# First modulation vectors by blocks of columns on TensorE, and a low-rank stage with buffers for every result

## The chip, the cores and the metric

The kernel runs on one core of a Trainium2 chip (trn2). The metric is the device time of one execution in microseconds (us). A core has a tensor engine (TensorE, PE in the profile; its weight loads are PEld), a vector engine (VectorE, DVE), a scalar engine (ScalarE, ACT), GpSimd (POOL) and a sync engine (SyncE, SP), which here does nothing but issue DMAs. Every engine works through its own instructions in order, and they meet by semaphores.

## The reference

Two residual layers on 256 positions of width 2048, all in float32. The part that this change touches is the start of the first layer:

```python
mod_all = jnp.einsum('bd,lde->lbe', jax.nn.silu(c), ada_w) + ada_b[:, None, :]   # six vectors of 2048 for each of two layers
shift1, scale1, gate1, shift2, scale2, gate2 = jnp.split(mod_all[i], 6, axis=-1)
h = rmsnorm(x) * (1 + scale1) + shift1
dx = h_prev - h                                   # h_prev is h shifted by one position
xr, xw, xk, xv, xa, xg = (h + dx * mu[i] for i in range(6))
r, k, v = xr @ w_rkv[0], xk @ w_rkv[1], xv @ w_rkv[2]
w = w0 + tanh(xw @ w1) @ w2                       # rank 96; the decay comes from it by a sigmoid
a = sigmoid(a0 + (xa @ a1) @ a2)                  # rank 96
g = sigmoid(xg @ g1) @ g2                         # rank 256
```

Then come the RWKV scan over 32 heads ("the mixing"), its output projection, a SwiGLU block, and a second layer with sparse attention and another SwiGLU block. `silu(c)` is one vector, so each of the 12 modulation vectors is a product of a vector with a 2048 x 2048 matrix of 16 MB.

## The kernel before, in words

The kernel is a list of blocks. Between blocks all engines meet at a barrier. Block 1 is `prologue` (L1232), block 2 `modulate_first` (L1421), block 3 `together` (L1437) with three `Linear` phases for r, k and v, block 4 `loras` (L1467), block 5 `rwkv` (L1571), and block 6 everything after it.

**Prologue.** SyncE loads `c`, the small tables, `x`, and then the first two vectors' matrices (shift1 and scale1) as 32 loads of 1 MB into a ring of six slots. A load holds, for each partition p, row 16p+k of one matrix, 2048 columns (L1262). VectorE multiplies each by one column of `sc` (silu of c) and adds it to `ada_acc` (L1370, L1373). After 16 loads TensorE sums `ada_acc` over the partitions: 16 matmuls with 128 columns of `ada_acc` as the stationary operand and a column of ones as the moving one (`ada_sum`, L1208 to L1216), so each has one moving column. A float32 matmul shows as two MATMUL and two LDWEIGHTS records. Meanwhile TensorE turns `x` around (L1397), the squares are added on VectorE (L1357) and summed by two matmuls (L1402), and VectorE normalizes `x` into `hpad`. Nothing of `hpad` can be modulated before the second vector is done, since each vector is complete only at its 16th load.

**Modulation and first Linear.** Block 2 modulates 16 tiles of `hpad`. In block 3 the first `Linear` has `prepare=Mixed`: ScalarE and VectorE build the 16 tiles of `xr` (L173, L179, L185, L202) between the splits of the first four weight units. A weight unit is 512 KB; `split_hi` (ScalarE, L1150) and `split_lo` (VectorE, L1155) round it into a high and a low half, and TensorE multiplies both with 512 and 256 columns (L1167, L1168), 8 pairs of matmuls for each unit.

**Later modulation vectors** are made beside the Linears, one row block per load, and `ada_sum` is called ten times in all.

**Low-rank stage** (`loras`). TensorE does three inner products (L1541) for w, g and a, then 24 outer groups (L1559, L1562), first 8 for w, then 8 for a, then 8 for g. ScalarE moves each group out of PSUM into one of two staging buffers `stg` (L1510, L1514), and GpSimd stores that buffer to memory (L1526). ScalarE writes a buffer again only when its last store has landed (L1507).

**rwkv** loads r, k, v, w, a for two tiles from memory (`tiles`, L1651 to L1655) once all stores have landed (L1673), prepares them, and starts with `stage_M(0)`.

Of the kernel before, what the change touches and what calls it, by code (L numbers as in the profile page):

```python
# [12 lines left out]
P = 128  # L13
# [41 lines left out]
PROLOGUE_ONLY = ("c_loaded", "rows_loaded", "x_loaded", "set", "ident", "blk", "mask_step", "masks", "sig_c", "silu_c", "x_even",  # L55
                 "x_odd", "rows_turned", "x_turned", "pv", "one_more")
# [227 lines left out]
class AddGated(Evac):  # L284
# [11 lines left out]
    def dve_start(self, dve):  # L296
        if self.squares:
            self.p.nc.vector.memset(self.p.sqacc[:], 0.0).then_inc(self.p.s("sums_zeroed"), 1)
            dve.wait_ge(self.p.s("sums_zeroed"), self.q0 // 8)
        self.p.mod_wait(dve, self.gate)  # L300

    def act(self, act, i, g, used):
        self.small_out(act, i, g, used)
        if not self.squares:
            return
        p = self.p
        act.wait_ge(p.s("x_added"), i * 2 + (self.g0 + g + 1))
        act.wait_ge(p.s("square_added"), i * 2 + (self.q0 + g))
        p.nc.scalar.activation(p.tmp[:], p.x[:, bass.ds(i * 4 + 2 * g, 2), :], ACT.Square).then_inc(p.s("squared"), 1)  # L309

    def dve(self, dve, i, g, used):
# [8 lines left out]
        if self.squares:  # L320
            dve.wait_ge(p.s("squared"), i * 2 + (self.q0 + g + 1))
            dve.wait_ge(p.s("square_added"), i * 2 + (self.q0 + g))
# [65 lines left out]
class Linear:  # L388
# [5 lines left out]
    def __init__(self, prog, phase, n, following, act_src, prepare=None, evac=None, ada=(), kt=UK, first_loaded=RAW, beside=(),  # L394
                 ready=None):
        p = self.p = prog
        self.phase, self.n, self.following, self.act_src, self.prepare, self.evac = phase, n, following, act_src, prepare, evac
# [51 lines left out]
    def scalar(self, act):  # L449
# [13 lines left out]
        if prepare:  # L463
            for k in range(KT - 2, KT):
                prepare.high(act, k)

# [25 lines left out]
    def vector(self, dve):  # L492
# [17 lines left out]
        if prepare:  # L510
            for k in range(KT - 2, KT):
                prepare.low(dve, k)
        for lo, hi, a in self.stretches:
# [33 lines left out]
    def tensor(self, pe):  # L547
# [31 lines left out]
    def pool(self, pool):  # L579
        self.evac.pool(pool)  # L580

# [374 lines left out]

class Program:
    def __init__(self, nc, ctx, ins, out):
        self.nc, self.ctx, self.i, self.out = nc, ctx, ins, out
        self.sems = {}  # L960
        self.split_units = 0
# [6 lines left out]
        self.squares_at = [8, 16, 24, 32, 40]  # L968
        self.squares = 8
# [7 lines left out]
        self.rows_done = None  # L977
        self.mods = {}
        self.layout()

    def s(self, name):
# [3 lines left out]
        return self.sems[name]  # L985

# [4 lines left out]
    def layout(self):  # L991
# [21 lines left out]
        self.ada_ring, _ = place("ada_ring", [P, 2, D])  # L1013
        self.ada_acc, o_acc = place("ada_acc", [P, D])
# [16 lines left out]
        self.cst, _ = place("cst", [P, 4])  # L1031
        self.rstd, _ = place("rstd", [P, T])
# [13 lines left out]
        self.lhid = v("lhid", [P, 4, T], o_act2)  # L1046
# [11 lines left out]
        self.sqfirst = v("sqfirst", [P, 2, T], o_split)  # L1058
# [15 lines left out]

        for j in range(2):
            b = {}
# [4 lines left out]
            for n in ("A", "DX2", "DX4", "D8B", "VK"):  # L1081
                b[n] = rw(f"{n}{j}", [P, 2, NC, HD])
            for n in ("Dd", "W"):
                b[n] = rw(f"{n}{j}", [P, NC, HD])
            b["in"] = rw(f"in{j}", [P, 5, T])
# [146 lines left out]
    def prologue(self, first):  # L1232
        nc, s, ps, I = self.nc, self.s, self.ps, self.i
        rows = [(0, 96, I["a_mu"][0].rearrange("m (k c) -> (m k) c", c=P))]
        for n, name in enumerate(("a_w0", "a_a0", "a_k_k", "a_k_a", "a_r_k", "a_ln_w", "a_ln_b", "final_norm")):
            a = I[name]
            if name == "a_r_k":
                a = a[0].rearrange("(k h) c -> k (h c)", h=2)
            elif name == "final_norm":
                a = a.rearrange("(k c) -> k c", c=P)  # L1240
            else:
                a = a[0].rearrange("(k c) -> k c", c=P)
            rows.append((1, (16 * n, 16 * n + 16), a))
        for layer in range(2):
            rows.append((2 + layer, 96, I["ada_b"][layer].rearrange("(k c) -> k c", c=P)))
        rows.append((4, (0, 4), I["b_kv_norm"][0].rearrange("(k c) -> k c", c=P)))
        rows.append((4, (4, 5), I["b_kidx_norm"]))
        tables = [(0, 96, PV_MU), (1, 128, PV_W0), (2, 96, PV_ADA), (3, 96, PV_ADA + 96), (4, 5, PV_KVN)]

        self.norms += 1  # L1250
        with nc.Block() as block:
            @block.sync
            def _(sp):
                sp.dma_start(self.sc[:], I["c"].rearrange("b (p k) -> p (b k)", k=KT)).then_inc(s("c_loaded"), 16)
                for t, r, a in rows:
                    r0, r1 = (0, r) if isinstance(r, int) else r
                    sp.dma_start(self.prow[r0:r1, t, :], a).then_inc(s("rows_loaded"), 16)
                sp.dma_start(self.xin[:], I["x"][0].rearrange("(a p) d -> p a d", p=P)).then_inc(s("x_loaded"), 16)
                for a in range(32):
                    if a >= 6:  # L1260
                        sp.wait_ge(s("ada_added"), a - 5)
                    sp.dma_start(self.first_ring[a % 6], self.ada_rows(a)).then_inc(s(f"first_loaded{a % 6}"), 16)  # L1262
                self.load_first(sp, first)

            @block.gpsimd
            def _(pool):
                self.arm(pool, LINEAR_ARMED)
                for t, v in ((self.ident, 0.0), (self.ones, 1.0), (self.blk, 0.0)):
                    nc.gpsimd.memset(t[:], v).then_inc(s("set"), 1)
                for n, v in enumerate((RMS_EPS, GN_EPS, 8 * 0.6931471805599453, 0.0)):  # L1270
                    nc.gpsimd.memset(self.cst[:, n:n + 1], v).then_inc(s("set"), 1)
                pool.wait_ge(s("set"), 7)
                nc.gpsimd.affine_select(out=self.ident[:], in_=self.ident[:], compare_op=ALU.not_equal, fill=1.0, base=0,
                                        pattern=[[-1, P]], channel_multiplier=1).then_inc(s("ident"), 1)
                pool.wait_ge(s("ident"), 1)
                for h in range(2):
                    nc.gpsimd.memset(self.blk[h * HD:(h + 1) * HD, h * HD:(h + 1) * HD], 1.0).then_inc(s("blk"), 1)
                    pool.wait_ge(s("blk"), h + 1)
                steps = [0]

                def select(out, in_, op, base, pattern, cm):
                    nc.gpsimd.affine_select(out=out, in_=in_, compare_op=op, fill=0.0, base=base, pattern=pattern,
                                            channel_multiplier=cm).then_inc(s("mask_step"), 1)
                    steps[0] += 1
                    pool.wait_ge(s("mask_step"), steps[0])

                def within(t, n):

                    v = t[:].rearrange("p (b q) -> p b q", q=n)
                    select(v, v, ALU.is_ge, 0, [[-n, P // n], [0, n]], 1)  # L1290
# [1035 lines left out]
```

## Time and profile before

| | |
|---|---|
| median of 3 runs | 2964.02 us (2958.07 to 2967.55) |
| profiled execution | 2968.07 us |
| its span, first to last instruction | 2966.5 us |
| mean granted TensorE clock | 0.946 of full |
| PE busy | 2695.2 us (91%) |
| DVE busy | 2008.4 us (68%) |
| ACT busy | 1320.7 us (45%) |
| mean DMA rate | 216 GB/s |

The span is cut by stages: the prologue and the modulation end at 142.3 us, where the first dense matmul starts; the three Linears end at 425.3 us; the low-rank stage and the loads of the mixing end at 537.1 us, where the first matmul of the mixing's `stage_M` starts. PEclk is the granted clock: 1.00 is 2.4 GHz and 0.50 is 1.2 GHz. "idle before <-" names what ended an engine's idle time.

### The profile page before, as it was taken

The page shows a single profiled execution, that of the slowest core. Times are in us where ns is not written, and L with a number is a line of the kernel's source. Part 1 is how long each engine was busy: PE and PEld are TensorE (multiplying, and loading weights), DVE is VectorE, ACT ScalarE, POOL GpSimd, SP SyncE. Part 2 cuts the span into 40 slices and gives each one's busy share as a digit, 9 for nine tenths or more (in the row PEclk, how much of TensorE's full clock was granted, in tenths as well). Part 3 has the DMA queues.
Part 4 walks back from the last instruction along what each step waited for, and adds up shares of the span by engine and source line. Part 5 has one row for each costly group of instructions (what it writes and reads, how often), then busy time and mean ns, then how long its engine had stood idle before and what let it go on. Part 6 is the DMA issues. An engine that isn't in the chain of part 4 may idle for free.

```text
span 2966.5 us, 55090 instructions
## 1 busy us (share of the span) xinstructions
PE 2695.2 (91%) x20605; PEld 2348.1 (79%) x20605; DVE 2008.4 (68%) x2597; ACT 1320.7 (45%) x2010; POOL 44.5 (2%) x88
## 2 busy tenths in 40 slices
PE   1299997699989899999999979989989999999998
PEld 1288875688878788888888868878778888888887
DVE  6778850688867777777777787654767755555556
ACT  1155542344444555444444444435445544444444
POOL 1000002000000000000000000000000000000000
PEclk6599998899999999999999999999989999999999
DMA  7669845434428678878788786832657866665653
GB/s 301 254 227 310 303 142 173 165 125 143 145 84 281 213 263 282 294 243 281 255 286 271 243 281 226 269 115 78 228 168 270 283 202 186 192 188 189 189 170 116
DMA packets 472655, 639.96 MB, mean 216 GB/s; under 512 B 21909, under 2 KB 427834, under 8 KB 451770
## 3 DMA queue, kind: packets, MB, share of 16 engines
q1 hardware_dynamic: 468666, 625.31, 63.2%
q0 software_dynamic: 3840, 12.59, 1.1%
q8 instruction: 103, 1.69, 0.2%
q14 instruction: 46, 0.38, 0.0%
HBM read 623.14 MB, written 14.68 MB: 215 GB/s over the span
## 4 chain that ended last, share of the span: by engine, by line
PE 62%; DVE 5%; ACT 2%; issue 1%; DVEq 0%; ACTq 0%
PE ps L1167 39%; PE ps L1168 20%; DVE wlo L1155 1%; PE ps L1214 1%; PE ps L862 1%; PE ps L853 1%; DVE nt L132 1%; ACT whi L1150 1%; DVE act L145 1%; DVE ada_acc L1200 1%; PE ps L889 0%; PE ps L1411 0%; DVE gsum L99 0%; DVE nt L930 0%; DVE x L317 0%
## 5 line engine op out<-in xcount | busy, mean ns | idle before, releaser
L1167 PE MATMUL ps<-act,whi 128*128 128x512 f32 x3808 | 1355.0, 401 | 40.6 <-DVE act L202 17.8
L1155 DVE TENSOR_TENSOR wlo<-raw,whi 128x1024 fp32r<-128x1024 f32 (+1 forms) x768 | 901.8, 1192 | 504.0 <-ACT whi L1150 501.4
L1168 PE MATMUL ps<-act,wlo 128*128 128x256 f32 x3808 | 1071.9, 281 | 0.0
L1150 ACT ACTIVATE whi<-raw 128x1024 fp32r<-128x1024 f32 (+1 forms) x768 | 774.8, 1030 | 666.0 <-PE ps L1168 663.9
L1167 PEld LDWEIGHTS ps<-act,whi 128*128 128x128 f32 x3808 | 724.4, 190 | 220.6 <-DVE wlo L1155 25.0
L1167 PE MATMUL ps<-hid,whi 128*128 128x512 f32 x2176 | 776.6, 399 | 11.9 <-DVE wlo L1155 9.0
L1168 PEld LDWEIGHTS ps<-act,wlo 128*128 128x128 f32 x3808 | 727.4, 191 | 0.0
L1168 PE MATMUL ps<-hid,wlo 128*128 128x256 f32 x2176 | 616.3, 283 | 0.0
L1167 PEld LDWEIGHTS ps<-hid,whi 128*128 128x128 f32 x2176 | 413.4, 190 | 113.3 <-DVE wlo L1155 11.2
L1168 PEld LDWEIGHTS ps<-hid,wlo 128*128 128x128 f32 x2176 | 412.7, 190 | 0.0
L1200 DVE SCALAR_TENSOR_TENSOR ada_acc<-ada_ring,sc,ada_acc 128x2048 f32<-128x2048 f32 x128 | 300.3, 2346 | 0.3
L1214 PE MATMUL ps<-ones,ada_acc 128*128 128x1 f32 x320 | 47.1, 281 | 80.3 <-DVE ada_acc L1373 80.3
L94 ACT ACTIVATE small<-ps 128x512 f32<-128x512 f32 x176 | 102.2, 580 | 34.9 <-PE ps L1168 34.9
L1214 PEld LDWEIGHTS ps<-ones,ada_acc 128*128 128x128 f32 x320 | 47.1, 237 | 81.5 <-DVE ada_acc L1373 81.1
L343 ACT ACTIVATE hid<-hf 128x512 f32 (+1 forms) x44 | 27.8, 632 | 158.1 <-DVE hf L357 158.1
L1637 DVE SCALAR_TENSOR_TENSOR ada_acc<-ada_ring,sc,ada_acc 128x512 f32<-128x512 f32 x112 | 79.3, 744 | 0.5 <-DMA ada_ring<-in_ada_w 0.5
L1837 DVE TENSOR_TENSOR_SCAN Ls<-carry,in 128x256 f32<-128x256 f32 x16 | 10.5, 680 | 89.1 <-DMA in<-scr 89.1
L309 ACT ACTIVATE tmp<-x 128x512 f32 (+1 forms) x32 | 20.2, 632 | 113.4 <-DVE x L317 113.4
L317 DVE SCALAR_TENSOR_TENSOR x<-gsum,mod,x 128x256 f32 (+1 forms) x128 | 56.4, 482 | 12.4 <-DVE gsum L99 11.6
L360 DVE TENSOR_TENSOR hid<-hf,hid 128x512 f32 (+1 forms) x44 | 30.5, 693 | 44.0 <-ACT hid L343 44.0
L340 ACT ACTIVATE sig<-sgt 128x512 f32<-128x512 f32 x44 | 27.8, 632 | 68.3 <-DVE sgt L99 68.1
L1690 ACT ACTIVATE DX<-ps 128x512 f32<-128x512 f32 x64 | 36.8, 591 | 46.7 <-PE ps L2025 46.6
(273 smaller groups left out, 2313.5 us busy)
## 6 DMA issues: line engine op xcount, KB each, us to landing
raw<-in_f_w SPq DMA_DIRECT2D x480, 512.0 KB, 4.5
ada_ring<-in_ada_w SPq DMA_DIRECT2D x172, 1024.0 KB, 7.3
raw<-in_a_w_rkv SPq DMA_DIRECT2D x96, 512.0 KB, 5.2
raw<-in_b_w_in SPq DMA_DIRECT2D x56, 512.0 KB, 3.9
raw<-in_f_w SPq DMA_DIRECT2D x64, 384.0 KB, 4.0
first_ring<-in_ada_w SPq DMA_DIRECT2D x20, 1024.0 KB, 6.4
raw<-in_a_w_o SPq DMA_DIRECT2D x32, 512.0 KB, 4.7
raw<-in_b_w_o SPq DMA_DIRECT2D x32, 512.0 KB, 5.6
```

The lines of the kernel that those rows point to most:

```text
L94: p.nc.scalar.activation(self.small[:, g], p.ps[:, 2 * g:2 * g + 2, T:2 * T], ACT.Copy).then_inc(p.s(f"small_out{g}"), 1)
L132: p.nc.vector.scalar_tensor_tensor(p.nt[:, k % 4, :], p.x[:, k, :], p.mod[:, at:at + 1], p.rstd[:], MUL, MUL).then_inc(p.s("normed"), 1)
L317: last = p.nc.vector.scalar_tensor_tensor(p.x[:, bass.ds(m, 1), :], p.gsum[:, g, b:b + 1, :], p.mod[:, bass.ds(m + 16 * self.gate, 1)], p. ...
L360: nc.vector.tensor_tensor(p.hid_lo[:, bass.ds(i * 2, 2), :], p.hf[:], p.hid_hi[:, bass.ds(i * 2, 2), :].bitcast(F32), SUB).then_inc(s("hid ...
L1150: self.nc.scalar.activation(self.whi[:, u % SPL, 0:n], self.raw[:, u, 0:n], ACT.Copy).then_inc(self.s("hi_ready"), 1)
L1155: self.nc.vector.tensor_tensor(self.wlo[:, u % SPL, 0:n], self.raw[:, u, 0:n], self.whi[:, u % SPL, 0:n].bitcast(F32), SUB).then_inc(self. ...
L1167: self.nc.tensor.matmul(o, hi[:, kk, c0:c1], src[:, k].rearrange("p a t -> p (a t)"), start=k == 0, stop=False)
L1168: last = self.nc.tensor.matmul(o[:, T:2 * T], lo[:, kk, c0:c1], src[:, k, 0, :], start=False, stop=k == ktotal - 1)
L1200: self.nc.vector.scalar_tensor_tensor(self.ada_acc[:], self.ada_ring[:, j % 2, :], self.sc[:, bass.ds(r * 2 + (a % 16 + j), 1)], self.ada_ ...
L1214: last = self.nc.tensor.matmul(self.ps[:, 7, m:m + 1], self.ada_acc[:, m * P:(m + 1) * P], self.ones[:, 0:1], start=True, stop=True)
L1637: last = nc.vector.scalar_tensor_tensor(acc, row, self.sc[:, n:n + 1], acc, MUL, ADD)
L1690: nc.scalar.activation(dst, src, ACT.Copy, scale=scale).then_inc(s(name), 1)
```

## The change

The prologue becomes a phase `Prologue`, the low-rank stage a phase `Loras` and the mixing a phase `Stage`, so that blocks 1 to 5 are one block. Semaphores that are no longer needed are cleared once, after the mixing.

The first two vectors are no longer made on VectorE. The 32 loads of 1 MB are cut by columns: the vectors are made in four quarters of 512 columns, and in each quarter there are 2 pieces (shift, scale) of 4 loads, each with 4 row blocks of 512 columns. The loads themselves are the stationary operands:

```diff
+    slots = 6
+    bank = (7, 5, 4, 6)
+    units = [(q, piece, kk) for q in range(4) for piece in range(2) for kk in range(4)]
+    last = 2
...
+    def part(self, pe, n):
...
+            nc.tensor.matmul(p.ps[:, self.bank[q], 0:8], p.ones[:], p.zeros[:], start=True, stop=False, skip_group_check=True)
+        pe.wait_ge(s(f"first_loaded{slot}"), 16 * (n // self.slots + 1))
+        for r in range(4):
+            for m in range(4):
+                last = nc.tensor.matmul(p.ps[:, self.bank[q], 4 * piece + m:4 * piece + m + 1],
+                                        p.first_ring[slot][:, r * 512 + m * P:r * 512 + (m + 1) * P], p.sc[:, 4 * kk + r:4 * kk + r + 1],
+                                        start=False, stop=n % 8 == 7 and r == 3, skip_group_check=True)
...
+        for n in range(len(self.units) - self.last):
+            self.part(pe, n)
+            if n in (2, 4):
+                self.squares(pe, range(8) if n == 2 else range(8, KT))
+                if n == 4:
+                    self.after_square(pe, KT - 1)
+                    pe.sem_inc(s("sum_square"), 1)
```

`squares` are 16 matmuls of ones with one squared tile (256 columns), in place of VectorE's sums. SyncE issues a load when the part six before it is done; the first four weight units are loaded ahead of the last two loads, the other four after them. After each quarter, VectorE and ScalarE add the bias, modulate four tiles and mix them:

```diff
+    def quarter_act(self, act, q):
...
+        act.wait_ge(s("mod_ready"), q + 1)
+        for k in (4 * q, 4 * q + 2):
+            nc.scalar.activation(p.hpad[:, k, 1:T + 1], p.hpad[:, k, 1:T + 1], ACT.Identity, scale=p.mod[:, 16 + k:17 + k],
+                                 bias=p.mod[:, k:k + 1]).then_inc(s("first_scalar"), 1)
+        for k in range(4 * q, 4 * q + 4):
...
+            m.m1(act, k, k)
+            if k > 4 * q:
+                m.copy(act, k - 1, (k - 1) % 4)
+        m.copy(act, 4 * q + 3, 3)
```

Three quarters belong to the prologue. The fourth is taken into the first Linear, in which TensorE makes the last two parts ahead of its fourth unit:

```diff
@@ Linear.scalar / Linear.vector, behind the splits of the first four units @@
+        if self.arriving:
+            self.arriving.last_quarter_act(act)
@@ Linear.tensor @@
+                    if self.arriving and g == 0 and q == 3 and starts:
+                        self.arriving.last_quarter_pe(pe)
                     if ready and g == 0 and starts:
                         ready.pe_wait(pe, kt * (q + 1))
```

In the low-rank stage ScalarE writes every outer group straight into a buffer of its own (`lmix[0]` for w, the new `aout` for a, over `ada_ring`, and `lmix[2]` for g). Nothing waits for a store any more but the loads of the mixing. The order of the groups is w and a by turns, g last; they go to eight PSUM banks:

```diff
+    groups = [(q, n + t) for n in range(0, 8, 2) for q in range(2) for t in range(2)] + [(2, n) for n in range(8)]
+    first = 4
...
+    def take(self, act, n):
...
+        act.wait_ge(s("lora_out"), n + 1)
+        o = p.ps[:, self.place(n), :].rearrange("p (m t) -> p m t", m=2)
+        if q == 2:
+            nc.scalar.activation(self.out(q, t), o, ACT.Copy).then_inc(s("lora_taken"), 1)
+            return
@@ rwkv, SyncE @@
-                for g in range(2):
-                    sp.wait_ge(s(f"stored{g}"), 16 * self.cgs_stored)
-                tiles(0)
-                for u in range(2):
-                    ada(0, u)
-                tiles(1)
+            loras.first_stored(sp)
+            tiles(0)
+            tiles(1)
+            loras.sync_rest(sp, (0, 2, 1, 3))
+            loras.all_stored(sp)
+            for u in range(2):
+                ada(0, u)
+            loras.sync_rest(sp, (4, 5, 6, 7))
+            loras.gates_stored(sp)
@@ rwkv, TensorE @@
+            gate = loras.taken_first
+            for n in range(4):
+                loras.product(pe, gate + n)
+            pe.wait_ge(s("lora_taken"), 3 + gate)
+            for j in range(2):
+                prep(0, False, j)
+            for n in range(4, 8):
+                loras.product(pe, gate + n)
+            pe.wait_ge(s("lora_taken"), loras.groups_taken)
             stage_M(0, 0, False)
```

`sync_rest` loads the weight units of the output projection. `rwkv` on ScalarE takes the eight gate groups between the steps that prepare the first tiles. The inner products, the body of the mixing and all that follows keep their instructions.

## Rows read from the trace of the kernel before

**Rows 1.** The page, chain that ended last, by engine: shares of the span.
```profile
PE 62%; DVE 5%; ACT 2%; issue 1%; DVEq 0%; ACTq 0%
```

**Rows 2.** Windows: start:end, length, busy (count) of PE, PEld, DVE, ACT, POOL, PEclk, DMA, GB/s.
```profile
0.00:142.30 142.30, 23.15 (x105) 21.58 (x106) 96.43 (x94) 22.14 (x38) 9.51 (x40) 0.58 0.74 285
142.30:160.60 18.30, 13.67 (x65) 11.26 (x66) 14.02 (x29) 12.99 (x27) 0.00 (x0) 0.90 0.28 88
160.60:432.00 271.40, 265.44 (x1507) 230.96 (x1507) 198.97 (x229) 142.87 (x211) 17.61 (x24) 0.99 0.78 261
425.30:431.20 5.90, 0.00 (x0) 0.00 (x0) 2.36 (x5) 2.29 (x5) 0.72 (x1) 0.83 0.13 44
431.20:462.40 31.20, 30.63 (x128) 23.70 (x128) 7.07 (x16) 7.64 (x17) 0.00 (x0) 0.92 0.32 101
462.40:512.60 50.20, 39.74 (x128) 28.61 (x128) 0.00 (x0) 17.55 (x39) 14.51 (x20) 0.76 0.57 187
512.60:537.10 24.50, 4.15 (x8) 2.25 (x8) 8.12 (x21) 9.38 (x21) 2.90 (x4) 0.61 0.61 207
```

**Rows 3.** Groups by line, 0 to 134 us: busy us, mean ns, idle before.
```profile
L1373 DVE SCALAR_TENSOR_TENSOR ada_acc<-first_ring,sc,ada_acc 128x2048 f32<-128x2048 f32 x19 | 44.7, 2351 | 1.9
...
L1402 PE MATMUL ps<-sqfirst,ones 128*128 128x256 f32 x4 | 2.1, 674 | 11.9 <-DVE sqfirst L1357 11.9
```

**Rows 4.** Timeline, 122 to 158 us: start, us, engine, line, operation, count [idle before].
```profile
122.14 6.99 PE L1214 MATMUL ps<-ones,ada_acc 128*128 128x1 f32 x32 [38.30 <-DVE ada_acc L1373]
...
142.31 0.76 PE L1167 MATMUL ps<-act,whi 128*128 128x512 f32 x1 [13.18 <-DVE act L202]
...
153.86 0.88 DVE L179 SCALAR_TENSOR_TENSOR mixf<-hpad,pv,m 128x256 f32<-128x256 f32 x2
...
156.43 1.09 DVE L202 TENSOR_TENSOR act<-mixf,act 128x256 fp32r<-128x256 f32 x3
...
157.66 0.47 PE L1167 MATMUL ps<-act,whi 128*128 128x512 f32 x1 [0.56 <-DVE act L202]
```

**Rows 5.** Windows of line L1214 alone: busy of PE and PEld, PEclk, DMA, GB/s.
```profile
122.10:129.20 7.10, 6.99 (x32) 6.90 (x32) 0.50 0.29 91
386.60:390.30 3.70, 3.62 (x32) 3.62 (x32) 1.00 0.69 212
```

**Rows 6.** Windows of all of PE: busy (count), PEclk, DMA, GB/s.
```profile
14.80:20.90 6.10, 5.98 (x32) 1.00 1.00 424
22.90:32.70 9.80, 0.00 (x0) 0.50 0.60 251
142.30:145.60 3.30, 3.29 (x10) 0.50 0.52 161
1280.30:1282.40 2.10, 2.10 (x21) 1.00 0.99 393
1282.60:1289.20 6.60, 6.60 (x26) 0.50 0.28 99
```

**Rows 7.** Timeline, 439 to 469 us: the last inner and first outer products.
```profile
439.60 0.48 DVE L241 SCALAR_TENSOR_TENSOR lmix<-hpad,pv,m 128x256 f32<-128x256 f32 x1
...
455.21 7.12 PE L1541 MATMUL ps<-lmix,raw 128*96 128x256 f32 x32 [0.31 <-PE ps L1541]
...
462.63 3.69 PE L1559 MATMUL ps<-lhid,raw 96*128 96x256 f32 x16 [0.30 <-PE ps L1541]
...
465.78 0.73 POOL L1526 DMA_DIRECT2D scr<-tmp  x1 [37.68 <-ACT tmp L1514]
...
468.77 0.84 ACT L1514 ACTIVATE tmp<-ps,pv 128x256 f32<-128x256 f32 x2 [2.57 <-DMA scr<-tmp]
```

**Rows 8.** Timeline, 504 to 547 us: gate products, first stage of the mixing.
```profile
504.85 3.69 PE L1562 MATMUL ps<-lhid,raw 128*128 128x256 f32 x16 [1.43 <-ACT tmp L1510]
...
522.68 0.94 SPq L1655 DMA_DIRECT2D in<-scr  x2
...
537.15 1.97 PE L2025 MATMUL ps<-rho_al,be 64*64 64x128 f32 x16 [3.07 <-DVE be L1827]
...
546.13 0.51 ACT L1700 ACTIVATE q<-in,pv 128x256 f32<-128x256 f32 x1 [2.72 <-DMA in<-scr]
```

More of the change, by code:

```diff
@@ L1031, in layout @@
         self.cst, _ = place("cst", [P, 4])
+        self.zeros, _ = place("zeros", [P, 8])
         self.rstd, _ = place("rstd", [P, T])
@@ new lines, in stage_C @@
+                        both(o, b["VK"][:, 0, c], b["BF"][:, c, 1], start=True, stop=False)
+                        if c:
+                            both(o, b["S"][:], b["rho_al"][q][:, c, 1], start=False, stop=False)
+                        else:
+                            at(pe, i, "W64", j)
+                        if c == 1 and j == 0:
+                            pe.wait_ge(s("mod_ready"), i + (sums0 + 1))
+                        pe.wait_ge(s("R"), i * 8 + (2 * c + j + 1))
+                        go()
@@ new lines, in stage_C @@
+                        last = both(bank(j, 0, col), b["Uu"][:], b["XE"][:, c, 1], start=False, stop=True)
+                        if c == NC - 1:
+                            last.then_inc(s("Yp"), 1)
+                    if c == 0:
+                        pe.wait_ge(s("ada_row"), i * KT + KT)
+                        for m in range(MS):
+                            for h in range(2):
+                                last = nc.tensor.matmul(ps[:, 3, T + m:T + m + 1], self.ada_acc[:, (MS * h + m) * P:(MS * h + m + 1) * P],
+                                                        self.ones[:, 0:1], start=h == 0, stop=h == 1)
+                        last.then_inc(s("ada_summed"), 1)
@@ new lines, in tensor @@
+            gate = loras.taken_first
+            for n in range(4):
+                loras.product(pe, gate + n)
+            pe.wait_ge(s("lora_taken"), 3 + gate)
+            for j in range(2):
+                prep(0, False, j)
+            for n in range(4, 8):
+                loras.product(pe, gate + n)
+            pe.wait_ge(s("lora_taken"), loras.groups_taken)
+            stage_M(0, 0, False)
+            stage_N(0, 0, False, True)
+            stage_C(0, 0, False, True)
+            stage_M(1, 1, True)
@@ new lines, in tensor @@
+            for i in range(1, L - 2, 2):
+                stage_N(i, 1, True, True)
+                stage_C(i, 1, True, True)
+                stage_M(i + 1, 0, True)
+                stage_N(i + 1, 0, True, True)
+                stage_C(i + 1, 0, True, True)
+                stage_M(i + 2, 1, True)
+            stage_N(L - 1, 1, True, False)
+            stage_C(L - 1, 1, True, False)
+            for j in range(2):
+                at(pe, L - 1, "y0", j)
+                mean(L - 1, j)
+            for j in range(2):
+                var(L - 1, j)
@@ L2247, in build @@
         w_o = dict(source=self.unit_sources(I["a_w_o"][0]))
-        self.prologue(rkv[0])
-        if self.stop == 0:
-            return
-        local = [n for n in self.sems if n in PROLOGUE_ONLY or n.startswith("first_loaded")]
-        self.nc.clear_and_free_semaphores([self.sems.pop(n) for n in local])
-        self.modulate_first()
         halves = (self.act, self.hid, self.act)
         mixed = Mixed(self, 0, halves[0])
-        phases, before = [], None
+        arriving = Prologue(self, mixed, rkv[0])
```

1634 lines of the change are left out of this document (843 added, 791 removed).

## The prediction

> **What bounds the kernel now.** I read the chain of waits first: TensorE is 62% of it [rows 1]. So a stage is worth what it holds TensorE's dense work back. The windows by stage show two places where TensorE does little: the 142.3 us ahead of the first dense matmul, where PE is busy 23.15 us and DVE 96.43, and the 111.8 us from the end of the Linears (425.3) to the first matmul of the mixing (537.1), where the clock is down to 0.92, 0.76 and 0.61 [rows 2]. The groups by line show what fills the first: VectorE adds 1 MB every 2.35 us, 19 and 11 times, its pace being nearly that of the loads (the DMA moves 424 GB/s at full share, 1 MB in 2.5 us) [rows 3, 6]. In the timeline the last sum takes 6.99 us from 122.14, and the first Linear starts at 142.31 with gaps for its tiles until the fourth unit at 157.66 [rows 4]. In the low-rank stage ScalarE waits for a store to land before it can empty PSUM (2.57 us at 468.77) [rows 7].
>
> **The parts on TensorE.** Removed: 32 vector steps of 2.35 us, two sums of 6.99, the barrier and the modulation of 16 tiles in one go. Added: 32 parts of 16 matmuls, each with a 128x128 float32 stationary operand and one moving column. This is the form of line L1214, 16 of them too, and its windows price a part: 6.99 us at a clock of 0.50, 3.62 us at 1.00 [rows 5]. The DMA brings a load in 2.5 us, so a part outlasts it at either clock, and TensorE becomes the engine that the loads wait for. Everything hangs on the clock.
>
> What the rows show of it: the sum at 122.14 keeps PE busy 6.99 of 7.1 us, and the clock stays at 0.50 all through (the prologue's other sum is alike). Dense matmuls of 512 and 256 columns from 142.3 have it up after 3.3 us. In the other direction, a sum starting at 1280.3 at clock 1.00 has it for 2.1 us and is at 0.50 from 1282.6; dense work needs until 1289.2 to get it back [rows 5, 6]. So one-column matmuls neither raise the clock nor hold it, however busy the row says PE is. I take 6.99 us for a part; the other end is 3.62.
>
> The Trainium skill has a rule that speaks for the other end: "TensorE: Matmul & The Clock Gate", section "What's actually happening", says that the throttled state is the default and that the engine's being busy releases it. Taken by busy time, the parts would run at 2.4 GHz, and the rival below would be the forecast. The same page, "LDWEIGHTS (loading the stationary operand)", gives columns / 1.2 GHz for a load; by it 32 loads of 128 columns are an estimated 3.4 us for a part at either clock, where the trace shows 6.99 and 3.62: the measurement decides, and the loads go by the clock.
>
> *Start to the first dense unit.* The transposes of `x` end at 20.9 [rows 6] as before. TensorE then does 30 parts in order: 30 x 6.99 = 209.7. Sixteen matmuls of squares lie between them: two such logical matmuls took 2.1 us cold [rows 3], so 16.5. Four opening matmuls of 8 columns at 0.44 (6.99 / 16) and the round trips at the ends of quarters: 3. To be taken off: stretches at the full clock. The clock fell 2 us after the transposes [rows 6], and each batch of squares (256 columns) may raise it for some 4 us that reach into the next part; every us at full clock does two of the slow ones, and the squares then halve. I take off 10; the bounds are 2 and 25. Dense work begins at 20.9 + 209.7 + 16.5 + 3 - 10 = 240. Meanwhile ScalarE and VectorE have made the first 12 tiles and split four units: quarter 2 was summed six parts earlier, 42 us, and each quarter's mixing takes 4 to 6 us, so this hides entirely.
>
> *To the end of the fourth unit.* A unit is 16 records: at full clock 16 x 0.176 = 2.8 us (265.44 us for 1507 records) [rows 2]; the first is slow for 3.3 us (10 records) [rows 6] and then fast for 6: 4.4. Three units: 10.0, to 250. The two last parts start fast, and lose the clock after 2 to 5 us: 3.3 us do 14.5 of the 32 matmuls, 17.5 more at 0.44 are 7.7: 11, to 261. Now a wait that wasn't there: the last quarter's sum, bias, modulation of two tiles on each engine (1.7 us together), and mixing of four tiles. Four tiles of mixing took 153.86 to 157.52, 3.7 us [rows 4], so 6 in all, and TensorE stands idle meanwhile: 267. ScalarE's splits of units 4 to 7 and VectorE's queue behind the quarter, but those units are not due before unit 3 ends. Unit 3 itself starts at the low clock: 4.4, to 271.5. Before, it ended at 157.66 + 2.8 = 160.5 [rows 4]. The term: **+111 us**, bounds +95 and +120.
>
> VectorE's 75 us of adds, its squares, the `modulate_first` block and the barriers fall out of the path and give nothing: all of it lies below TensorE's 240. The loads are slowed to one in 7 us; their pieces of 2 KB for 8 KB cost nothing as long as a load in a ring of six lands in under 42 us. GpSimd's masks, the order of the table copies, the earlier table load, `zeros`, and the renumbered counters are off every path, at zero.
>
> **The low-rank stage.** The first gap goes: no barrier, so TensorE starts the inner products at 425.3 instead of 431.2, unit by unit as `mixed` allows (2.36 us of VectorE's mixing are left then [rows 2], less than the first unit's 3.6). Inner: 32 records at full clock take 7.12 [rows 7], the g product has 64: 7.1 + 14.2 + 7.1 = 28.4, since the clock need not fall (it was at 0.50 in the first 9 us before): 453.7. The mixing of 16 tiles for a runs beside it: its last tile came at 439.6 [rows 7], 15 us ahead of its product. Outer w and a: 16 records, four groups, took 3.69 [rows 7], so 16 groups take 14.8; ScalarE empties one in 0.84, under 0.92, with nothing to wait for: 468.5. The sigmoid's table load now falls inside the inner products. Four gate groups, 1.85 each (16 records are two groups, 3.69 [rows 8]): 7.4, to 475.9. Were the first tiles there? Group 3 leaves PSUM at 458.5, its store lands 3 us after it is issued (465.78 to 468.77 [rows 7]), and from the loads of the first tiles at 522.68 to `stage_M`, with all that prepares it, was 14.5 us [rows 8]. Issued at 462 they allow `stage_M` at 476.5, so TensorE's own work decides. `prep`, four logical matmuls, 2.1; four more gate groups, 7.4: 485.4. With half a us at each of four waits, `stage_M` starts at 487 for 537.1: **-50**. Then the mixing's own start: the second pair of tiles is now loaded right behind the first, where ScalarE used to wait for it until 546.13, ahead of copying a finished product [rows 8], some 3 us; and the clock was low: 2 more. **-55** together, bounds -40 and -62. GpSimd's stores (0.72 each, 24 of them [rows 7]) fit below one each 0.92. The weights of the output projection are asked for later, but not due for 400 us. The loads for the third gate wait on SyncE behind the stores of the gates; they are needed some 8 us after `stage_M` starts, when they have been under way about as long, and I take zero, at most +4 (the one place where a queue could hurt).
>
> **Sum.** Against the profiled execution, 2968.07 us: +111 - 55 = +56, 3024. It lies 4 us above the median of the runs, so 3020.
>
> **Rivals.**
> *The full clock.* The parts run at 2.4 GHz because the engine is busy. Then 30 x 3.62 = 109, squares and the rest 10: dense work at 140; three units 8.4, two parts 7.3, the wait 6, unit 3 2.8: 164.5, +4 in place of +111; with -55 the time is about 2913. For it: at the start of the execution the clock is 1.00 while PE has done nothing, so it is not only dense work that leaves it up; the transposes ran at 1.00. Against it: both cold sums, and the falls inside warm ones. It decides from the first part on: at 3.62 a part the kernel is faster, and the two come out even when a part averages about 5.1 us.
> *Half way.* Squares and semaphore waits let the clock come and go, a part averages 5 to 5.5: 2960 to 2980, no difference to speak of. Against it: only 16 of 500 matmuls have columns enough, and they are over by the fifth part.
> *The low-rank stage gives little.* If its products stay at 1.2 GHz (as 0.76 in the window of the outer ones says they did in part), inner, outer and gates take twice 58 at worst; half of it slow is +29: about 3047. Against: before, each loss of clock there followed a gap of 2 to 6 us, and the gaps go.
>
> **How the numbers follow.** The forecast has 0.83, the full clock 0.08, half way 0.03, the poor low-rank stage 0.06. The forecast's own bounds (95 to 120, -62 to -40) are 2997 to 3044, with the extremes of both terms unlikely together; I give 3000 to 3043, which leaves the full clock out. Within 0.3% is what a measurement of this kernel can't tell from no change: 9 us. Faster by more: 0.10; within: 0.02; slower: 0.88.
>
> **What would show it.** Right: PEclk 0.50 from 25 us to 240 except near the squares; 16 matmuls of a part in 7 us; TensorE's idle time ended by a DMA almost nowhere there; the first dense matmul near 240; a pause of 6 us ahead of the fourth unit. In the low-rank stage, from the last matmul of the third Linear to `stage_M` 62 us, where it was 112, at a clock near 1. Wrong: a part in 3.6 us, or the first dense matmul near 140; or parts that wait for their loads.

## The result, and the profile after

Four executions of the changed kernel gave a median of 3037.92 us (3026.82 to 3047.11), and four of the kernel before on the same chip 2965.78 (2958.07 to 2979.39): a ratio of 1.0237, 95% interval 1.0185 to 1.0288. The change makes the kernel slower. The profiled execution took 3037.87 us, its span 3036.3, at a mean granted clock of 0.933.

The page after: the granted clock in 40 slices of 76 us, the chain that ended last by engine, and the group of the parts. PE is busy for 95% of the span, and the extra time is still there: it is in the slices 0.7, 0.5, 0.5.

```profile
PEclk7558999999898999999999998999989999999999
PE 62%; DVE 4%; ACT 1%; issue 1%; DVEq 0%; ACTq 0%
L981 PE MATMUL ps<-sc,first_ring 128*128 128x1 f32 x640 | 130.6, 341 | 0.1
```

The same stages as in [rows 2], in windows after: to the first dense matmul (226.8), to the end of the fourth weight unit (257.8), to the end of the Linears (520.2), to `stage_M` (581.0), and to the first transposed values (600.3).

```profile
0.00:226.80 226.80, 211.89 (x1038) 206.84 (x1038) 27.47 (x73) 29.29 (x59) 9.55 (x41) 0.59 0.55 187
226.80:257.80 31.00, 25.34 (x130) 23.26 (x131) 7.75 (x15) 7.00 (x13) 0.00 (x0) 0.67 0.06 16
257.80:520.20 262.40, 262.40 (x1506) 230.29 (x1505) 195.54 (x222) 139.72 (x204) 16.89 (x23) 0.99 0.80 268
520.20:581.00 60.80, 58.39 (x266) 47.90 (x265) 19.66 (x47) 37.83 (x83) 17.41 (x24) 1.00 0.54 183
581.00:600.30 19.30, 6.51 (x160) 6.28 (x161) 5.64 (x12) 3.01 (x8) 0.72 (x1) 0.78 1.05 353
```

VectorE's 96.43 us of the first stage are down to 27.47 and TensorE's 23.15 up to 211.89. The low-rank stage takes 60.8 us, where it was 111.8.

The timeline of PE at the start: transposes, then parts (L981) and squares (L993). An L981 group of 32 records is one part.

```profile
14.77 5.50 PE L1012 MATMUL ps<-ident,xin 128*128 128x128 f32 x32 [5.42 <-DMA xin<-in_x]
20.25 9.20 PE L981 MATMUL ps<-sc,ada_ring 128*128 128x1 f32 x64
29.31 6.96 PE L981 MATMUL ps<-sc,first_ring 128*128 128x1 f32 x32
36.14 5.78 PE L993 MATMUL ps<-tmp,ones 128*128 128x256 f32 x16
41.76 9.97 PE L981 MATMUL ps<-sc,first_ring 128*128 128x1 f32 x64
51.59 6.25 PE L993 MATMUL ps<-tmp,ones 128*128 128x256 f32 x16
57.99 3.70 PE L981 MATMUL ps<-sc,first_ring 128*128 128x1 f32 x32
...
80.86 21.47 PE L981 MATMUL ps<-sc,first_ring 128*128 128x1 f32 x100
```

Windows of PE over the same stretch: length, busy (count), granted clock, DMA share, GB/s.

```profile
20.20:25.20 5.00, 5.00 (x48) 1.00 1.05 388
26.00:39.00 13.00, 13.00 (x56) 0.50 0.91 322
40.00:45.00 5.00, 4.94 (x38) 1.00 0.10 37
57.00:62.50 5.50, 5.35 (x45) 1.00 0.00 0
64.00:82.00 18.00, 17.69 (x84) 0.50 0.47 161
82.00:225.00 143.00, 142.39 (x668) 0.50 0.53 177
```

The clock comes up once during the transposes and once within each batch of squares, and falls within the parts that follow. From 64 to 225 us nothing but parts and the opening matmuls of the quarters runs, and it stays at 0.50, with PE busy for 142.39 of the last 143 us. The part at 57.99 took 3.70 us, the one at 29.31 took 6.96: the two prices of [rows 5].

The rule that the Trainium skill gives in "TensorE: Matmul & The Clock Gate", section "What's actually happening", that a busy engine releases the throttle, doesn't hold for this window.

The timeline of PE at the last two parts shows the pause before the fourth unit. Before, that unit began after 0.56 us [rows 4].

```profile
236.72 10.35 PE L981 MATMUL ps<-sc,ada_ring 128*128 128x1 f32 x64
252.73 0.80 PE L1637 MATMUL ps<-act,whi 128*128 128x512 f32 x1 [5.66 <-DVE act L203]
```

The low-rank stage after, on PE (L733 the inner products, L711 and L714 the outer ones), and the start of the mixing. In [rows 8] the gate groups were four calls with waits between them.

```profile
527.62 14.05 PE L733 MATMUL ps<-lmix,raw 128*128 128x256 f32 x64 [0.34 <-DVE lmix L242]
...
549.51 14.05 PE L711 MATMUL ps<-lhid,raw 96*128 96x256 f32 x64 [0.41 <-PE ps L733]
563.40 7.07 PE L714 MATMUL ps<-lhid,raw 128*128 128x256 f32 x32
...
581.00 1.09 PE L2206 MATMUL ps<-rho_al,be 64*64 64x128 f32 x16 [0.78 <-ACT lmix L653]
...
600.32 1.12 PE L2206 MATMUL ps<-ident,vb 64*64 64x64 f32 x16 [12.81 <-DVE A L2009]
```

The last line is a wait that wasn't there: TensorE stands still for 12.81 us in the mixing's first step, for `A` from VectorE. SyncE's queue (start and length of its issues) and VectorE over that stretch:

```profile
557.50 23.27 SPq L1828 DMA_DIRECT2D in<-scr  x4
580.82 5.17 SPq L1605 DMA_DIRECT2D raw<-in_a_w_o  x4
586.04 4.00 SPq L1649 DMA_DIRECT2D ada_ring<-in_ada_w  x2
```

```profile
597.37 0.88 DVE L1810 TENSOR_SCALAR ada_acc<-ada_ring,sc 128x512 f32<-128x512 f32 x2 [12.21 <-DMA ada_ring<-in_ada_w]
...
599.49 1.28 DVE L2009 TENSOR_TENSOR A<-ps,m_A 128x512 f32<-128x512 f32 x2
```

The four loads of tiles are two pairs. The first pair leaves from 557.5 to 558.5. `tiles(1)` then stands in the queue until 579.8, since some of its buffers are single ones that the first tiles still occupy; SyncE's longest wait from 550 to 605 us is for VectorE to be done with them (total, times, longest):

```profile
SPq L1786 <- DVE q L2009: 21.2, 1, 21.2
```

Four weight units are queued behind it, and behind these the two loads for the third gate. VectorE comes to the gate's multiplication (L1810) before it comes to `A`, waits 12.21 us for the load, and TensorE waits for VectorE.

The account of the two profiled spans, 69.8 us: the fourth unit ends at 257.8 for 160.5, **+97.3**; the rest of the Linears takes 262.4 us for 264.8, **-2.4**; the low-rank stage to `stage_M` 60.8 for 111.8, **-51.0**; from there to the first transposed values 19.3 for 9.1, **+10.2**; the rest of the mixing 353.8 for 336.0, **+17.8**; all behind it **-2.1**.

Each experiment was timed together with the kernel before on its own chip, so the ratios to before are the thing to compare. In this table every kernel's marks in its profile are in us: the first dense matmul; the first matmul of `stage_M`; the first of the transposed values; the end of the mixing (VectorE's clearing of `sqacc`); the span; and the length from `stage_M` to the end of the mixing.

| kernel | dense | stage_M | values | mixing ends | span | stage_M to end |
|---|---|---|---|---|---|---|
| before | 142.3 | 537.2 | 546.3 | 882.2 | 2966.5 | 345.1 |
| before, again | 142.7 | 535.1 | 543.8 | 888.5 | 2974.2 | 353.4 |
| after | 226.8 | 581.0 | 600.3 | 954.1 | 3036.3 | 373.1 |
| e1_wide64 | 141.3 | 488.0 | 507.6 | 850.1 | 2927.2 | 362.0 |
| e2_wide16 | 232.2 | 589.5 | 608.8 | 949.9 | 3033.3 | 360.4 |
| e3_old_prologue | 141.9 | 486.0 | 505.2 | 850.8 | 2931.7 | 364.8 |
| e4_queue | 232.4 | 587.0 | 594.0 | 943.2 | 3020.1 | 356.2 |
| e5_wide64_queue | 142.6 | 490.5 | 497.6 | 848.0 | 2922.5 | 357.4 |
| e6_old_prologue_queue | 142.0 | 485.2 | 492.3 | 844.2 | 2921.8 | 359.0 |
| e7_sums32 | 142.6 | 534.4 | 543.1 | 892.6 | 2971.4 | 358.2 |
| e9_best | 141.8 | 485.2 | 492.2 | 840.0 | 2907.7 | 354.7 |
| e10_wide32 | 228.8 | 583.3 | 602.3 | 945.9 | 3031.9 | 362.6 |

### The profile page after: what moved, and what is told of

It reads as the page before. It is cut to its first block, busy times and chain, and to the rows that moved or that the text cites. A ratio compares the mean times of both kernels' runs of the same rounds, so it can differ in the third digit from the quotient of the medians.

```text
span 3036.3 us, 56971 instructions
## 1 busy us (share of the span) xinstructions
PE 2889.1 (95%) x21601; PEld 2553.3 (84%) x21601; DVE 1932.8 (64%) x2563; ACT 1322.6 (44%) x2018; POOL 44.6 (1%) x89
## 4 chain that ended last, share of the span: by engine, by line
PE 62%; DVE 4%; ACT 1%; issue 1%; DVEq 0%; ACTq 0%
PE ps L1637 38%; PE ps L1638 19%; DVE wlo L1625 1%; PE ps L1304 1%; PE ps L1313 1%; PE ps L1684 1%; DVE nt L133 1%; ACT whi L1620 1%; DVE ada_acc L1670 0%; DVE act L146 0%; PE ps L1340 0%; PE ps L1706 0%; PE ps L1395 0%; PE ps L1324 0%; DVE gsum L100 0%
## 5 line engine op out<-in xcount | busy, mean ns | idle before, releaser
L981 PEld LDWEIGHTS ps<-sc,first_ring 128*128 128x128 f32 x640 | 130.5, 318 | 0.6 <-issue 0.5
L981 PE MATMUL ps<-sc,first_ring 128*128 128x1 f32 x640 | 130.6, 341 | 0.1
L981 PE MATMUL ps<-sc,ada_ring 128*128 128x1 f32 x384 | 73.5, 328 | 0.0
L981 PEld LDWEIGHTS ps<-sc,ada_ring 128*128 128x128 f32 x384 | 73.4, 300 | 0.0
```

The source lines that it names most:

```text
L981: last = nc.tensor.matmul(p.ps[:, self.bank[q], 4 * piece + m:4 * piece + m + 1], p.first_ring[slot][:, r * 512 + m * P:r * 512 + (m + 1) ...
```

## The experiments

**How many columns move.** The changed kernel with each product of a part moving the same column several times, for which each gets as many columns of PSUM:

```diff
+WIDE = 64
-p.ps[:, bank[q], 4 * piece + m:4 * piece + m + 1],  ...  p.sc[:, 4 * kk + r:4 * kk + r + 1]
+p.ps[:, bank[q], WIDE * (4 * piece + m):WIDE * (4 * piece + m + 1)],
+                 ...  p.sc[:, 4 * kk + r:4 * kk + r + 1].to_broadcast([P, WIDE])
```

The opening matmul of a quarter covers 8 * WIDE columns, and VectorE reads every WIDE-th.

> The changed kernel with 64 equal moving columns (the silu column repeated by a stride of 0) in place of one in every matmul of the parts; results, loads and order are the same, the kernel does strictly more work. Theory A (one moving column leaves TensorE at 1.2 GHz, and the part's 7 us are that clock): the clock comes up to 1.00 for most of the prologue, a part takes 3.6 to 5.3 us, the first dense matmul is near 130 to 185 us instead of 227, and the time is 40 to 95 us below the changed kernel's, about 2945 to 3000. Rival B (a float32 stationary operand straight from the ring costs 7 us a part whatever is streamed, or the loads do): a part stays at 7 us or gets longer, the time is that of the changed kernel or up to 40 us more.

> The same with 16 equal moving columns. Theory A: either the clock comes up as with 64 (a part near 3.7 us, time 70 to 95 us below the changed kernel), or it doesn't, and then a part stays near 7 to 7.5 us, time 0 to 15 us above it; no value between but by the share of time at either clock. Rival B: a part at 7 us and the clock has nothing to do with it.

> The changed kernel with 32 equal moving columns in each product of the first vectors. e1 with 64 columns had the clock at 1.00 throughout, e2 with 16 at 0.50 from 80 to 220 us. Theory (what keeps the clock is how many columns move): between them, either the clock stays 1.00, a part takes 3.6 us and the first dense matmul starts near 141; or it stays 0.50, a part takes 7 us and the start is near 230; a value between (say 160 to 200) means that it goes up and down. Rival (the share of busy time decides, and e1 differed by something else): 0.50 and about 230, as for 1 and 16 columns, since TensorE is as busy in all of them. I expect 1.00 with a chance of about a half.

64 columns: 2939.49 us (2928.79 to 2949.51), ratio to before 0.9884 [0.9848, 0.992]: faster than the kernel before, where one column was slower. Theory A holds, and the gain over the changed kernel, 98 us by the medians, is just above its range. Its page and a window (busy of PE, PEld, DVE, ACT, POOL; clock; DMA share; GB/s), and the timeline of four parts:

```profile
PEclk9999999998989999999999989999989999999999
```

```profile
80.00:140.00 60.00, 59.36 (x519) 58.18 (x519) 13.41 (x28) 12.55 (x24) 0.00 (x0) 1.00 0.93 312
```

```profile
59.99 14.40 PE L982 MATMUL ps<-sc,first_ring 128*128 128x64 f32 x128
```

A part takes 3.6 us, as the one-column form does at full clock, so the 63 added columns cost nothing: PEld is busy for 58.18 of the 59.36 us, and the moving columns pass beside the loads. The first dense matmul starts at 141.25, where the rival of the full clock said 140.

32 columns took 3033.52 us and 16 columns 3034.85 us, one execution each. A window of the kernel with 32, then of the one with 16:

```profile
80.00:140.00 60.00, 59.70 (x279) 59.41 (x279) 4.58 (x13) 4.16 (x10) 0.00 (x0) 0.50 0.43 141
```

```profile
80.00:140.00 60.00, 59.66 (x280) 59.59 (x281) 7.75 (x21) 8.11 (x20) 0.00 (x0) 0.50 0.48 158
```

PE is busy for 59.36, 59.70 and 59.66 of 60 us in the three, and the clock is 1.00, 0.50 and 0.50. By busy time the three can't be told apart, so it isn't that which keeps the clock here; the number of moving columns, in the parts and in the one opening matmul of a quarter, is all that was changed. I gave 32 columns an even chance to hold it, and they don't.

In all of these kernels the transposes have the clock at 1.00 before the first part. With 64 columns the third part, from 27.77, runs at that clock, and it doesn't fall before 157.8; with 32 the third part is slow:

```profile
27.77 3.74 PE L982 MATMUL ps<-sc,first_ring 128*128 128x64 f32 x32
```

```profile
29.84 7.01 PE L982 MATMUL ps<-sc,first_ring 128*128 128x32 f32 x32
```

So 64 columns are shown to hold a clock that is up. Whether they would raise one that is down isn't shown.

**The two halves of the change apart.** The kernel before's prologue and modulation as blocks of their own (VectorE makes the first vectors), then the first Linear with `arriving=None` and `prepare=mixed`; `Loras` and `Stage` as changed:

```diff
-        arriving = Prologue(self, mixed, rkv[0])
-        phases, before = [arriving], arriving
+        self.prologue(rkv[0])          # as before, with its barrier
+        self.modulate_first()          # as before
...
-                                 arriving=None if q else arriving))
+                                 arriving=None))
```

> The low-rank stage and the mixing of the changed kernel, with the prologue, the modulation and the first Linear of the kernel before (two vectors summed on VectorE, two blocks ahead of the rest). Theory: the two halves of the change are separate, so this keeps the low-rank stage's gain of 51 us and the queue's loss of 10: about 40 us below the kernel before, 2915 to 2935. Rival C (the mixing that is 14 us longer in the changed kernel's profile is part of having one block): only 25 us below, about 2940. Rival D (the low-rank gain is given back later): within 10 us of the kernel before.

2931.96 us (2929.48 to 2941.34), ratio 0.9854 [0.9819, 0.9888], some 43 us below before, as the theory had it; rivals C (25) and D (within 10) are out. The low-rank half alone is a gain. The intervals of its ratio and of that with 64 columns overlap: at full clock the parts on TensorE are worth no more than VectorE's adds, since both prologues hold the first dense matmul until 141 or 142, with the DMA at 0.93 of its share in the new one.

**SyncE's queue.** The changed kernel with the second tiles' loads, and the weights that follow them, behind the loads for the gate:

```diff
 tiles(0)
-tiles(1)
-loras.sync_rest(sp, (0, 2, 1, 3))
 loras.all_stored(sp)
 for u in range(2):
     ada(0, u)
+tiles(1)
+loras.sync_rest(sp, (0, 2, 1, 3))
 loras.sync_rest(sp, (4, 5, 6, 7))
```

> The changed kernel with SyncE's queue reordered at the start of the mixing: after the first tiles come the wait for the stores of w and a and the first two loads of modulation rows, then the second tiles, then the weights of the output projection. Theory: the changed kernel's 12.8 us pause of TensorE ahead of the transposed values goes (VectorE waited 12.2 us for modulation rows whose load stood behind the second tiles and four weight units), so 9 to 13 us below the changed kernel, about 3027. Rival: the second tiles (not due before the buffers are free) come later by as much and the pause becomes theirs: 0 to 4 us.

3026.29 us (3015.79 to 3035.15), ratio 1.0168 [1.0126, 1.021]; the changed kernel had 1.0237 [1.0185, 1.0288]. Its queue and PE at the start of the mixing:

```profile
577.92 0.92 SPq L1649 DMA_DIRECT2D ada_ring<-in_ada_w  x2
585.79 1.10 SPq L1828 DMA_DIRECT2D in<-scr  x2
586.94 13.07 SPq L1605 DMA_DIRECT2D raw<-in_a_w_o  x8
```

```profile
594.00 0.68 PE L2206 MATMUL ps<-ident,vb 64*64 64x64 f32 x16 [0.51 <-DVE A L2009]
```

The gate's loads leave at 577.9 instead of 586.0, and the wait for `A` falls from 12.81 to 0.51 us. `stage_M` to the transposed values is 7.0 us, 12.3 less. That the order of the queue made the pause is shown. That it gives 12 us of time is not, since the two intervals overlap: see the next two.

**The same queue with either prologue that starts at 142.**

```diff
+WIDE = 64                                  # e5: with the matmuls of e1
-        arriving = Prologue(self, mixed, rkv[0])
+        self.prologue(rkv[0])              # e6: with the blocks of e3
@@ rwkv, SyncE, both @@
 tiles(0)
-tiles(1)
-loras.sync_rest(sp, (0, 2, 1, 3))
 ...
+tiles(1)
+loras.sync_rest(sp, (0, 2, 1, 3))
```

> The 64 equal moving columns together with the reordered queue. Theory: the two gains add, since one lies in the prologue and one at the start of the mixing: the pause there 7 us instead of 19.6, about 12 us below the kernel with 64 columns alone, 2922 to 2932, and some 1.6% below the kernel before. Rival: the loads moved ahead take back elsewhere what the pause gives: no difference from the 64 columns alone (2939).

> The old prologue with the new low-rank stage and the reordered queue. Theory: 12 us below the same without the reordering, about 2920; this and the 64 columns with the reordering lie within 10 us of each other, for the new prologue at the full clock starts its first dense matmul where the old one does (141 against 142 us) and has one pause of 6 us more.

e5: 2934.93 us (2924.04 to 2949.69), ratio 0.9903 [0.9874, 0.9932], no less than 64 columns without it (0.9884). Its theory, 2922 to 2932 us, missed. e6: 2921.79 (2916.52 to 2925.95), 0.9847 [0.9819, 0.9874], beside 0.9854; it lies 13 us below e5, where I expected at most 10. In both the pause went (7.0 us to the values, for 19.6 and 19.2), and in neither does the time tell it. The last column of the table says why in part: from `stage_M` to the end of the mixing the four kernels with the new queue take 354.7 to 359.0 us, mean 356.8, the four others with the changed low-rank stage besides the changed kernel itself (373.1) 360.4 to 364.8, mean 362.5. Of 12 us some 6 are left at the end of the mixing, and 6 us (0.2%) is less than these intervals can tell.

About half of the other 6 can be found right behind the pause. Waits of TensorE in the 45 us from the first transposed values, first in e1, then in e5 ("issue": nothing that the profile shows ended them):

```profile
PE ps L2207 <- issue: 2.7, 1, 2.7
```

```profile
PE ps L2207 <- issue: 7.1, 3, 3.6
```

These sum to 6.4 to 7.6 us in the four kernels with the new queue and to 2.7 to 4.7 in the five with the changed low-rank stage and the old one. Kernels with before's low-rank stage have 5.6 to 7.1 there. What TensorE waits for in them, and where the rest goes, stays open.

**The later sums.** The ten sums of the kernel before (L1214) too move one column, and eight of them lie in dense work at full clock, where [rows 6] shows one that loses it for 6.6 us. The kernel before with 32 columns in each:

```diff
-self.ps[:, 7, m:m + 1], self.ada_acc[:, m * P:(m + 1) * P], self.ones[:, 0:1]
+self.ps[:, 7, 32 * m:32 * m + 32], self.ada_acc[:, m * P:(m + 1) * P], self.ones[:, 0:32]
```

> The kernel before with 32 equal moving columns in place of one in the ten sums over partitions, nothing else. Theory A (one moving column lets the clock go): the eight sums that lie in dense work keep 1.00, and the 4 to 7 us at 0.50 behind each of them vanish; each costs 1.6 to 3.5 us now, so 12 to 28 us less in all, 2950 to 2965 against about 2975; the two sums of the prologue stay cold, having nothing ahead of them. Rival B: the falls come from the gap between the engines around the sum and stay; no difference. Rival A2: 32 columns are still too few and the falls stay as they are.

> The kernel before, unchanged, for a second profile. From the transposed values to the end of the mixing it took 336 us, and 341 to 354 us in the five profiles with the new low-rank stage, whose instructions there are the same. Theory (scatter between executions): this profile has it at 340 to 350. Rival C (the single block or the queue's order costs some 10 us there): 334 to 338 again.

2961.51 us (2954.2 to 2972.97), ratio 0.9969 [0.9948, 0.9989]: a gain of 9 us, less than I expected. Windows of PE of 12 us around two of the eight sums, from 2 us ahead of each, first in the kernel before, then with 32 columns:

```profile
1278.00:1290.00 12.00, 12.00 (x64) 0.72 0.53 190
1837.00:1849.00 12.00, 12.00 (x64) 0.72 0.49 176
```

```profile
1285.80:1297.80 12.00, 12.00 (x82) 1.00 0.51 183
1834.20:1846.20 12.00, 12.00 (x65) 0.72 0.51 176
```

Some falls vanish and some stay: the mean clock of eight such windows, each from 2 us ahead of its sum, is 0.81 in before, 0.79 in its second profile (the one run of e8, 2975.75 us) and 0.90 with 32 columns. One profile says little here. In the ten profiles with one-column sums the mean is 0.75 to 0.88, and in 41 of their 80 sums the clock holds through the sum; in the two with 32 columns it is 0.90 and 0.95, and 11 of 16 hold. The profile of this kernel is also its slowest execution, 2972.97 us, so the gain can't be read from it by stages. The cold sum at 122 us stays at 0.50 and takes 7.00 us with 32 columns, 6.99 with one [rows 5].

e8's own question, the length from the values to the end of the mixing, came out at 344.7 us: scatter between executions, as the theory had it, and not the 334 to 338 of rival C.

**The best of both.** e6 with the 32-column sums:

```diff
+        self.prologue(rkv[0])              # with the blocks of e3 and the order of e4
-self.ps[:, 7, m:m + 1], self.ada_acc[:, m * P:(m + 1) * P], self.ones[:, 0:1]
+self.ps[:, 7, 32 * m:32 * m + 32], self.ada_acc[:, m * P:(m + 1) * P], self.ones[:, 0:32]
```

> The kernel before's prologue, the new low-rank stage, SyncE's queue with the second tiles' loads ahead of the weight units (all as in e6_old_prologue_queue), and the ten column sums over 32 equal columns instead of one. e6 took 2921.8 and the sums alone gave 9 us of the kernel before. If the two add: 2913, ratio to before 0.982. If the sums' gain was the full clock of stretches that e6 has anyway: 2920 to 2923, ratio 0.985.

2909.42 us (2905.47 to 2917.16), ratio 0.9794 [0.977, 0.9819], where adding gains would give 0.982 and e6's gain alone 0.985; e6 had 0.9847 [0.9819, 0.9874]. So the two gains add, as far as two intervals that touch can tell. Windows of PE from the end of the mixing to the end, of e6 and of this kernel:

```profile
844.20:2921.80 2077.60, 2004.38 (x11380) 0.98 0.68 224
```

```profile
840.00:2907.70 2067.70, 1993.99 (x11380) 0.98 0.68 225
```

The same 11380 records take 9.9 us less, at a granted clock whose two digits don't show it. By the trace's clock records it is at 0.50 for 86.3 us of this stretch in e6 and for 79.9 in e9, which is worth an estimated 3.2 us (half of the difference); the rest isn't explained. The ten profiles with one-column sums take 2074.5 to 2086.0 us for this stretch, e7 2078.8 and e9 2067.8. This kernel has the lowest median here, and it keeps nothing of the change's first half.

## Why the prediction was right, and where it was off

*The parts on TensorE, +111, was +97.3: right in mechanism.* A part took 6.9 us at a clock of 0.50 (100 records in 21.47 us from 80.86), and TensorE was what the loads waited for. The first dense matmul came at 226.8 for 240. Of the 13 us too many, 8.5 are the stretches at full clock: I took off 10 us and windows of 1 us show 18.5 from 20.9 on: to 25.6, 39 to 45.9 and 56 to 62.9 (the squares are counted in that). 3.6 more are 30 parts of 6.87 instead of 6.99. The step that was mis-sized is thus the one I had bounded by 2 and 25. From there to the end of the fourth unit I had 31.5 us, and it was 31.0, with a pause of 5.66 for 6.

The same instructions in e4 began dense work at 232.4: there only 13 us from 20.9 on are at full clock. Some 6 us of this term are thus scatter between executions.

One reading under it was wrong. The prediction has the clock at 1.00 from the start of the execution and the transposes running at it, and puts that down in favour of the full clock. The view prints 1.00 there, but the records say otherwise: up to 19.6 us they come every 0.21 us, from then on every 0.11, so the transposes began at the low level and the clock came up within them.

```profile
14.80:19.60 4.80, 4.73 (x23) 1.00 1.01 428
19.60:20.90 1.30, 1.25 (x12) 1.00 0.97 410
```

*What hides, hides.* Modulation and mixing of three quarters, VectorE's adds, the barriers: 211.89 of the 226.8 us are TensorE's, and nearly all the rest lies before its first transpose.

*The full clock (0.08).* It didn't happen in this kernel. e1 is that rival built: dense work at 141.25 (forecast 140), and its time by the ratio is 0.9884 x 2965.8 = 2931 (forecast 2913). Of the 18 us between, 15 are the term of the low-rank stage's end below, and 3 are the fourth unit: it ends at 167.6 us for 164.5, since the clock fell to 0.50 in the 5.66 us pause ahead of it too. The break-even of a part, 5.2 us when the sum is redone (the prediction says 5.1), becomes an estimated 4.7 with the low-rank stage's end as measured (15 us less gain over 32 parts); 3.6 and 6.9 lie on its two sides, as forecast.

*Half way (0.03).* It has the two levels mixed only up to 63 us, as its own "against" said.

*The low-rank stage, -50, was -51.0.* 60.8 us for 62; the clock in its window is 1.00, which rules out the rival of slow products (0.06). e3 and e6 show the same 60.8 and 59.8 with the other prologue. The argument against that rival was looser than it reads: before, the clock also fell at 473.5, behind gaps of 1.07 and 1.22 us, not of 2 to 6. The rival's own sum is 3049, not 3047.

*The mixing's own start, -5, was +10.2: wrong.* The step that failed is "the second pair of tiles is now loaded right behind the first ... some 3 us", and with it the zero for the third gate's loads, which "are needed some 8 us after `stage_M` starts, when they have been under way about as long ... at most +4". The tiles are asked for earlier but can't be taken earlier: the buffers are single. What changed is that SyncE stands at them with the gate's loads queued behind. e4 shows the 12.3 us. I had read the queue for the stores it waits for, not for the buffers. The pause of 12.3 us stands against the bound of 4. Without it (e4) the stretch takes 7.0 us for 9.1, so the -5 itself was -2.1, and -2.1 + 12.3 = +10.2.

*The sum of the terms.* I had +111 - 50 - 5 = +56; the three measured +97.3 - 51.0 + 10.2 = +56.5. That they agree so closely is luck: an error of -13.7 and one of +15.2 cancel.

*The rest of the mixing, not in the sum, +17.8 in the profiles.* The three profiles of kernels with before's low-rank stage have 336.0, 344.7 and 349.5 us from the values to the end of the mixing, and the nine of the changed one 341.1 to 353.8. The profile of before that all differences are taken against has the shortest of them, and after the longest, so much of the term is scatter between executions; what remains is open. Without it, +97.3 - 51.0 + 10.2 - 2.4 - 2.1 = +52.0 gives 3020 for the profiled execution; with it, it is 3038, near the upper end of the range.

## What to carry to other kernels

Before a reduction is moved onto TensorE, price its matmul at both levels of the clock from rows of the same form, and ask what the clock was in the stretch before and after such rows; busy time on the page doesn't tell. Where a moving operand is one column, repeating it is a one-line edit that may cost nothing and hold the clock, and it is measured, not assumed: 64 columns did it in the prologue and 32 didn't; among dense work 32 gave 9 and 12 us, of which only a part is shown to be the clock's. When a load is moved ahead in a queue, ask for its buffer too: if that isn't free, it becomes a wait ahead of all that is queued behind it.

## What the runs showed of the hardware

- Matmuls of a 128x128 float32 stationary operand with 1, 16 and 32 moving columns ran for 60 us with gaps of less than 0.7 us in all at a granted clock of 0.50; with 64 columns, as busy, they kept the 1.00 that the transposes had brought.
- Transposes of 128x128 float32 with 128 moving columns began at the low level and had the clock up after 4.7 us (14.9 to 19.6 us in the kernel before); one-column matmuls from 82 to 225 us of the changed kernel didn't.
- At full clock such a matmul takes the same time with 64 columns as with one: 3.60 and 3.62 us for 32 records.
- The loads go by the granted clock: in a part PEld is busy as long as PE at both levels (6.90 of 6.99 us and 3.62 of 3.62 [rows 5]).
- With parts at full clock the DMA was at 0.93 of its share and 312 GB/s in the prologue, with pieces of 2 KB, and dense work began at 141.3 us, where it began at 142.3 with VectorE's adds.
